# A hybrid decoder layer on 8 cores: sample units of attention moved, first loads of the interleaved stage cut into paced pieces

**Trace summary.** How to read it: one execution, slowest core, us unless ns; L and a number is a source line. 1 busy time by engine, 2 the same in 40 slices (tenths; PEclk the granted TensorE clock), 3 DMA queues, 4 the chain that set the end, 5 groups by cost and what they waited for, 6 DMA issues and landing times.

```text
span 1809.7 us, 28421 instructions; the slowest of 8 cores (1800.6 to 1809.7 us)
## 1 busy us (share of the span) xinstructions
PE 1768.1 (98%) x9856; PEld 915.0 (51%) x9856; DVE 720.4 (40%) x1856; ACT 393.5 (22%) x1056; POOL 208.8 (12%) x274
## 2 busy tenths in 40 slices
PE   6999979999999999999999999999999999999997
PEld 2466635544554554555444444456666655544443
DVE  0000356777777776444112112122222222245766
ACT  0111224443434433111111111111111111004321
POOL 3000000111111111100000000000000000005433
PEclk9999989999999999999999999999999999999999
DMA  9940643444544445822444444446333333567733
GB/s 149 170 76 1 85 58 59 76 64 66 71 71 70 68 73 76 152 36 36 81 70 70 72 84 83 77 82 114 66 63 66 62 65 69 120 149 208 223 129 116
DMA packets 125032, 159.49 MB, mean 88 GB/s; under 512 B 78880, under 2 KB 96800, under 8 KB 121888
## 3 DMA queue, kind: packets, MB, share of 16 engines
q0 software_dynamic: 39392, 97.34, 33.3%
q1 hardware_dynamic: 85504, 60.35, 14.4%
HBM read 218.66 MB, written 22.42 MB: 133 GB/s over the span
## 4 chain that ended last, share of the span: by engine, by line
PE 96%; DMA 3%; DVE 0%; issue 0%; POOL 0%; DVEq 0%; ACT 0%; ACTq 0%; SPq 0%; POOLq 0%
PE ps L448 26%; PE ps L437 26%; PE ps L353 14%; PE ps L456 13%; PE ps L476 13%; PE ps L363 2%; DMA SCR<-SCR 2%; PE ps L410 1%; DMA RING<-w 1%; PE ps L380 1%; PE ps L325 1%; POOL XT L775 0%; DVE RING L747 0%; PE ps L395 0%; PE ps L389 0%
## 5 line engine op out<-in xcount | busy, mean ns | idle before, releaser
L437 PE MATMUL ps<-XT,RING 128*128 128x512 bf16 (+2 forms) x2560 | 484.4, 348 | 0.0
L448 PE MATMUL ps<-XT,RING 128*128 128x512 bf16 (+2 forms) x2560 | 483.7, 347 | 0.0
L448 PEld LDWEIGHTS ps<-XT,RING 128*128 128x128 bf16 x2560 | 250.5, 98 | 220.1
L437 PEld LDWEIGHTS ps<-XT,RING 128*128 128x128 bf16 x2560 | 244.9, 98 | 221.6 <-issue 15.2
L710 DVE SCALAR_TENSOR_TENSOR SCR<-SCR,ps 128x512 f32<-128x512 f32 (+2 forms) x80 | 48.6, 608 | 482.1 <-PE ps L456 482.1
L353 PE MATMUL ps<-XT,RING 128*128 128x512 bf16 (+2 forms) x768 | 147.4, 355 | 18.7 <-DMA RING<-w 12.4
L507 ACT ACTIVATE SCR<-SCR,nm 128x257 f32<-128x257 f32 (+1 forms) x272 | 133.9, 494 | 124.8 <-DVE nm L630 117.2
L771 POOL DMA_DIRECT2D RING<-w x112 | 59.7, 541 | 724.4 <-PE ps L448 511.7
L556 ACT ACTIVATE SCR<-ps 128x512 f32<-128x512 f32 (+2 forms) x80 | 42.7, 534 | 425.9 <-PE ps L448 425.9
L456 PE MATMUL ps<-YC,RING 128*128 128x512 bf16 (+2 forms) x640 | 130.7, 347 | 0.0
L456 PE MATMUL ps<-QA,RING 128*128 128x512 bf16 (+2 forms) x640 | 130.7, 347 | 0.0
(11 more groups left out here) (132 smaller groups left out, 1308.8 us busy)
## 6 DMA issues: line engine op xcount, KB each, us to landing
RING<-w POOLq DMA_DIRECT2D x112, 512.0 KB, 5.5
y<-RING SPq DMA_DIRECT2D x16, 1024.0 KB, 4.4
RING<-w POOLq DMA_DIRECT2D x112, 128.0 KB, 3.1
XT<-x SPq DMA_DIRECT2D x18, 512.0 KB, 5.7
XT<-xt POOLq DMA_DIRECT2D x8, 512.0 KB, 23.2
YC<-w POOLq DMA_DIRECT2D x8, 512.0 KB, 43.3
YC<-x SPq DMA_DIRECT2D x16, 256.0 KB, 6.5
QA<-x SPq DMA_DIRECT2D x16, 256.0 KB, 6.3
```

The lines of the kernel that those rows point to most:

```text
L437: ins = e.matmul(bank(b)[:, 0:w], lhsT=slot(i)[:, kc, :], rhs=xcut(n)[:, kc, :], start=kc == 0, stop=kc == 15)
L448: ins = e.matmul(bank(b)[:, 0:w], lhsT=slot(i)[:, kc, :], rhs=xcut(n)[:, kc, :], start=kc == 0, stop=kc == 15)
```

**Starting point.**

| what | value |
|---|---|
| time, median of 3 runs | 1811.13 us (1811.02 to 1813.18) |
| time of the profiled execution | 1811.48 us |
| span in the profile, slowest core (core 3) | 1809.7 us |
| spans of cores 0, 2, 4, 6 | 1800.6, 1800.8, 1801.4, 1800.7 us |
| spans of cores 1, 3, 5, 7 | 1807.1, 1809.7, 1807.7, 1809.0 us |
| mean granted clock, cores 0, 2, 4, 6 | 0.998, 0.997, 0.997, 0.998 |
| mean granted clock, cores 1, 3, 5, 7 | 0.995 each |
| TensorE matmul busy | 1768.1 us (98%) |
| VectorE, ScalarE, GpSimd busy | 720.4, 393.5, 208.8 us |
| share of the chain that ended last | PE 96%, DMA 3% |
| matmuls of the chunk stage (L437) | 484.4 us, x2560, 200.7 to 739.0 us |

**Computes.**

```python
proj = jnp.einsum('bld,de->ble', x, w_in)                     # 2048 -> 9728 columns
gb, gc, h, z_c, q, k, v, z_a, gate_c, gate_a = jnp.split(proj, SPLIT_OFFSETS, axis=-1)
conv_out, conv_state = short_conv(gc * h, conv_prev, conv_w)  # three taps
y_c = jax.nn.silu(z_c) * gb * conv_out
o, k_state, v_state = attend_fn(q, k, v)   # window 128, ALiBi, sinks; 16 heads, 4 KV heads, head 64
y_a = jax.nn.silu(z_a) * o
merged = (jax.nn.sigmoid(gate_c) * jnp.einsum('blc,cd->bld', y_c, w_conv_out)
          + jax.nn.sigmoid(gate_a) * jnp.einsum('bla,ad->bld', y_a, w_attn_out))
out = jnp.einsum('bld,de->ble', merged, w_out)
y = layer_norm(ALPHA * x + out, ln_g, ln_b)
```

**Change tried.** The sample units move from places 4 to 7 to places 8 to 11, behind tile 1. Ring entries 8 to 11 join the quartered ones, each cache is loaded in four pieces, and the loop over quarters begins at entry 8; piece q waits for `p_c` to reach `20 * (q // 16) + (q % 16) * 20 // 16`, the first one for none. The first eight quarters are each preceded by one piece of a cache. From entry 12 on the waits have the values of before. The buffer that uneven units take while the sample tables are alive is used up to place 11.

```diff
-UNITS = [(0, j, rp) for j in range(2) for rp in range(2)] + [(16, j, sp) for j in range(2) for sp in range(2)] + \
-        [(t, j, rp) for t in range(1, 16) for j in range(2) for rp in range(2)]
+UNITS = [(t, j, rp) for t in (0, 1, 16, *range(2, 16)) for j in range(2) for rp in range(2)]
...
-            odd = YC[:, 15232:16256] if UN[u] < 8 else TABS[:, :]
+            odd = YC[:, 15232:16256] if UN[u] < 12 else TABS[:, :]
...
-        QUARTERED = range(12, 40)
+        QUARTERED = range(8, 40)
...
-                        e.wait_ge(d_cache, 32)
+                        e.wait_ge(d_cache, 16 * 8)
...
-            e.dma_start(out=YC[:, 4352:8448], in_=ckt_d[:, :]).then_inc(d_cache, 16)
-            e.dma_start(out=vc, in_=cv_d.rearrange("b s e -> s b e")).then_inc(d_cache, 16)
-            for i in range(8, 12):
-                ring_load(i)
-            for q in range(28 * 4):
-                i, quarter = 12 + q // 4, q % 4
+            for q in range(32 * 4):
+                i, quarter = 8 + q // 4, q % 4
                 if quarter == 0:
                     _, s, val = RINGLOADS[i - NRING]
                     e.wait_ge(s, val)
 
-                e.wait_ge(p_c, 20 * (q // 16 + 1) + (q % 16) * 20 // 16)
+                if q > 0:
+                    e.wait_ge(p_c, 20 * (q // 16) + (q % 16) * 20 // 16)
+                if q < 8:
+                    if q < 4:
+                        e.dma_start(out=YC[:, 4352 + 1024 * q:5376 + 1024 * q], in_=ckt_d[:, 1024 * q:1024 * q + 1024]).then_inc(d_cache, 16)
+                    else:
+                        e.dma_start(out=vc[:, 4 * q - 16:4 * q - 12, :], in_=cv_d[4 * q - 16:4 * q - 12].rearrange("b s e -> s b e")).then_inc(d_cache, 16)
                 e.dma_start(out=RING[:, i % NRING, quarter * 512:(quarter + 1) * 512],
                             in_=w_d[RINGLOADS[i][0]][:, quarter * 512:(quarter + 1) * 512]).then_inc(d_w[i % NRING], 16)
```

**Outcome.** New time over old: 0.9929, so faster.

The changed kernel takes 1799.21 us (median of 4 runs, 1798.50 to 1799.48) against 1812.16 us for the kernel before (4 runs, 1811.02 to 1813.80): a ratio of 0.9929, 95% interval 0.9917 to 0.9941, so 12.95 us faster. Some runs, whatever the kernel, have the cores of a die at a lower clock and take longer; all medians and ratios here are of the undisturbed ones. The table sets the two profiled executions side by side.

A forecast was written before the change was run, and what follows sets the result against it. TensorE bounds the kernel (98% of the span is matmul), so only waits can be won; all cores near 1796.5 us of span, plus 1.8 us, stated as 1798.1 us, with leftover wait 1798.5 us; range 1795.5 to 1803.5 us.

The forecast's parts named there:

- The gain on the slowest core: At the first unit's product with the values: 12.1 us wait for the transpose plus 1.3 us slower matmuls, 13.4 us gained.
- The other cores bound the gain: Even cores, ending near 1801 us already, wait less and gain about 4.5 us, putting all cores near 1796.5 us of span.
- The reading of parity: Even-numbered cores were taken as those with the shorter transpose wait, ending near 1801 us at clock 0.998 against 0.995.
- The leftover: Some remaining wait of an early transpose, raising the forecast from 1798.1 to 1798.5 us.
- Why the transpose was slow: First transpose, 27.8 us against 3.2 median, met a 4 MB burst; spreading it gives three quarters of the old rate.
- A transpose of 10 us costs nothing: TensorE reaches the waiting product 16.0 us after the first transpose's start, so 10 us, three times the median, is free.
- The sample units are the same work in other places: Moved sample units add no work; last cache piece leaves at the eighth product, their scores come behind the seventeenth.
- The other side, 25.6 us for each early transpose: Early transposes still queue behind cache pieces, 9.6 us over slack, two or three times: about 1817 us; slower given 0.04.

**Why the prediction was right.**

The forecast was 1798.5 us, in a range of 1795.5 to 1803.5 us; measured were 1799.21 us. The main cause is shown: in the kernel before, the first transpose of attention probabilities went into the DMA engines together with a burst of 4 MB of caches and weights, landed after 24.3 to 27.8 us on four of the eight cores (in the profiled execution), and TensorE waited 8.6 to 12.1 us for it there. In the changed kernel it lands after 5.6 to 7.0 us and no core waits. Moving the sample units alone, with the burst left in, changed nothing (ratio 1.000) and left waits of up to 13.1 us. With only the caches or only the weights of the burst whole and the other half paced, the longest wait was 0.5 us and the time 1799.16 or 1800.17 us.

- **The gain on the slowest core, 12.1 us of wait and 1.3 us of low clock.** It held. Core 3 went from 1809.7 to 1795.9 us, 13.8 us against 13.4 us.
- **The other cores bound the gain.** It was said that the even cores wait less, would gain about 4.5 us, and that all cores would end near 1796.5 us. The even cores gained 3.3 to 4.4 us, and all eight ended at 1795.9 to 1797.5 us. The reading of parity was wrong, though: which cores wait long is drawn anew in each execution. With the units alone moved they were cores 1, 2, 5 and 6. What marks them in both profiles is how soon the first load of the burst, the key cache, lands: after 8.2 to 8.5 us on cores that wait long, after 10.7 to 11.3 us on the others. Where it lands soon, most of the value cache with its short packets has passed before the transpose starts, and more of the weights with their long packets stand beside it. The sum held because nearly always some of eight cores draw the long wait, and some the short one.
- **The leftover.** 0.4 us were added for a remaining wait of an early transpose. No core had one; the time was still 1.1 us above the 1798.1 us that stood without it, so that the total came so close to 1798.5 us is in part luck. The sum also has a slip: a span of 1796.5 us and 1.8 us over it make 1798.3 us; 1798.1 us follows from the slowest core, 1809.7 - 13.4 + 1.8.
- **Why the transpose was slow.** The prediction blamed 4 MB in flight, and saw the cure in spreading them to three quarters of the old rate. (It took 29.9 us for the landing of the last blocks; that is the median of four, and the last one took 33.1 us. Between 200 and 230 us the queue of caches and weights moved 2.36 MB on core 3 in place of 3.71 MB, 64%.) This step failed in part. With the same 4 MB in the same small pieces but no pacing at all, the kernel took 1801.85 us, ratio 0.9940, so most of the gain comes without pacing. Packets of the two queues pass one for one, so the length of the packets beside its own sets what a transpose pays: 369 ns for a bulk packet with weights in whole rows, 115 ns with a quarter of the columns. With the 24 pieces still unpaced but of whole rows, every core waited 1.8 to 5.0 us and the time was 1805.3 us. So the row length is worth about 3.5 us of the gain without pacing, which is 11 us; the rest, 7.5 to 8 us, comes with the cut into 24 pieces that leave over 14 us, caches and weights in turn.
- **A transpose of 10 us costs nothing.** It held, with room for the first one: with half of the burst left in (both caches at once) the first transpose landed after 12.7 to 16.3 us, the longest wait was 0.5 us, and the time 1799.16 us. The 16.0 us between its issue and TensorE's need are a threshold; the old burst was just over it on four cores (16.2 to 17.4 us) and far over it on the others (24.3 to 27.8 us). The second transpose has less room, about 12.5 us: with unpaced pieces of whole rows it landed after 14.5 to 18.4 us, and every core waited for it.
- **The sample units are the same work in other places.** True alone (ratio 1.000). The prediction named the order, the last cache piece at the eighth product and the scores behind the seventeenth, but gave the move no value. With paced loads and the old places, every core waited 2.0 to 3.9 us for the last cache piece, and the time was 1803.07 us.
- **The other side, 25.6 us for each early transpose.** It did not come: neither of the first two transposes took over 7.4 us on any core of the changed kernel, and without pacing none of the first three took over 18.2 us.

Left open: why the first load of the burst lands after 8 us on some cores and after 11 us on others in the kernel before, which goes with a long and a short landing of the first transpose, and how the 8 us between the old burst and the unpaced pieces with whole rows divide between the spacing of the instructions and the alternation of cache and weight pieces.

**What to carry to other kernels.**

A small DMA that TensorE waits for should not meet a bulk load of long rows on another queue. Look at the landing of that one DMA, not at its median, and set it against the time until its result is needed; here the first transpose cost nothing below about 16 us and the second nothing below about 12.5 us. Where the bulk load must run then, short rows (107 against 256 ns for each packet, with everything else equal) help, smaller loads of different kinds in turn help more, and pacing by the consumer's progress takes the rest (waits of at most 1.6 us here), but each paced load then needs its first user moved behind it. On several cores, look at each core's wait in each execution: the time is that of the core which draws the worst.

**What the runs showed of the hardware.**

**Two queues, one packet each.** In 5 us of the kernel before the queue of caches and weights and the queue of transposes sent 470 and 455 packets on core 0, and 194 and 189 on core 3, at 0.86 and 0.61 MB of bulk data against 0.12 and 0.05 MB of transposes. The share in time on core 0 was 102.0% to 20.5%: fair by packets, not by time.

**Smaller loads, a shorter time.** The two 1 MB loads cut into pieces of 256 KB and the four 512 KB blocks into pieces of 128 KB were 11 us faster even unpaced, since what TensorE waited for was a small DMA of another queue. The Trainium skill, DMA: Bandwidth & Descriptors, in "Bandwidth", asks for DMAs of 1 MiB or more. For the bulk load's own rate that may hold; no run here shows it.

**The clock after a wait.** With the paced loads and the sample units in their old places, TensorE waits for a piece of the value cache. Stretches of 5 us show its busy time (the first number behind the length) and the granted clock (the third number from the end). Core 5, with a wait of 3.9 us:

```profile
230.00:235.00 5.00, 3.69 (x19) 1.48 (x16) 3.78 (x8) 1.47 (x3) 1.28 (x2) 1.00 1.22 131
235.00:240.00 5.00, 2.42 (x24) 1.06 (x25) 1.75 (x9) 0.54 (x3) 0.00 (x0) 0.74 0.88 128
240.00:245.00 5.00, 5.00 (x22) 2.16 (x21) 2.32 (x10) 1.54 (x7) 0.53 (x1) 0.92 0.00 0
```

Core 1 of the same run, with a wait of 2.0 us:

```profile
235.00:240.00 5.00, 4.18 (x37) 2.06 (x38) 2.74 (x14) 2.08 (x8) 0.00 (x0) 1.00 0.90 79
```

The first lost clock and the second did not. The kernel before, core 3, with a wait of 12.1 us, shows the floor:

```profile
230.00:235.00 5.00, 0.00 (x0) 0.00 (x0) 0.00 (x0) 0.00 (x0) 0.00 (x0) 0.63 1.19 123
235.00:240.00 5.00, 1.89 (x9) 0.76 (x10) 1.81 (x12) 0.79 (x4) 0.00 (x0) 0.50 0.86 36
240.00:245.00 5.00, 5.00 (x21) 2.12 (x20) 1.06 (x6) 1.85 (x9) 0.00 (x0) 0.84 0.27 52
```

0.50 is the lower of the two levels, 1.2 of 2.4 GHz. The engine had been idle from 226.0 us on when it fell, and the clock stayed low for the first work behind the wait: 32 matmuls took 8.33 us in place of 7.01 us. The Trainium skill, TensorE: Matmul & The Clock Gate, in Part 1, tells of a gate that lets half of the pulses through after idleness; the trace agrees.
